# Moving a gate's logarithm and second exponential to VectorE, with new orders of takes, loads and squares

## What was changed

For z takes ScalarE keeps the one exp; VectorE adds 1, takes a reciprocal and multiplies. The takes of a pair are put in another order, with v takes between k, q and z takes, and pair 0's z takes are spread among pair 1's. In layer 0 half of the first tile's squares go to VectorE, the later tiles of x are loaded from GpSimd's queue between the weights, and the products y are issued between the two halves of a pooling group. Ahead of the attention, the order of the squares, the last RMS root and the passes of the takes is changed.

```diff
-REST = [(nm, t) for nm in 'kqvz' for t in range(4)]
+REST = [('k', 0), ('v', 0), ('k', 1), ('k', 2), ('k', 3), ('v', 1), ('q', 0), ('q', 1),
+        ('q', 2), ('v', 2), ('q', 3), ('z', 0), ('z', 1), ('v', 3), ('z', 2), ('z', 3)]
+LOOP0 = [(0, 'z', 0), (1, 'k', 0), (1, 'v', 0), (0, 'z', 1), (1, 'k', 1), (1, 'k', 2), (1, 'v', 1), (0, 'z', 2),
+         (1, 'k', 3), (1, 'q', 0), (1, 'v', 2), (0, 'z', 3), (1, 'q', 1), (1, 'q', 2), (1, 'v', 3), (1, 'q', 3),
+         (1, 'z', 0), (1, 'z', 1), (1, 'z', 2), (1, 'z', 3)]
...
-G_MOVE = (NC_ - 2) * NS + 10
+G_MOVE = (NC_ - 2) * NS + 14
...
-        for tt in range(1, NTT):
-
-            e.wait_ge(d_win[2 * tt + 1], 16)
-            e.dma_start(out=xT[:, tt, :, :], in_=xT_d[tt]).then_inc(d_x[tt], 16)
-
+
+        e.wait_ge(d_win[NC_ - 1], 16)
...
         for c in range(NC_):
+            if c == NC_ - 2:
+                pool_xload(e, 1)
             e.dma_start(out=Win[:, c, :, :, :], in_=awin_d[c]).then_inc(d_win[c], 16)
...
         e.dma_start(out=Wout0[:], in_=awout_d).then_inc(d_wout0, 16)
+        pool_xload(e, 2)
+        pool_xload(e, 3)
...
-        for c in range(NC_):
+        for c in range(0, NC_, 2):
             act_sq(e, 0, c)
...
         if nm == 'z':
-            e.wait_ge(a_f1, a + 1)
-            e.activation(out=lnv[a % 2][:], in_=lnv[a % 2][:], func=AF.Ln, bias=1.0).then_inc(a_f2, 1)
+            return
...
-        e.activation(out=lnv[a % 2][:], in_=lnv[a % 2][:], func=AF.Exp, scale=-1.0 if nm == 'z' else -0.5).then_inc(a_f3, 1)
+        if nm == 'z':
+            return
...
+        for c in range(1, NC_, 2):
+            e.wait_ge(d_x0[c // 2], 16)
+            if c >= 2:
+                e.wait_ge(p_sq, c - 1)
+            e.tensor_tensor(sqb[1][:], xap(c, 0), xap(c, 0), ALU.mult).then_inc(v_sq, 1)
...
+            nadd = dve_front(e, tt, 0, 0, nadd)
+            nadd = dve_front(e, tt, 0, 1, nadd)
             for g in range(4):
-                if g + 1 < 4:
-                    nadd = dve_front(e, tt, g + 1, nadd)
                 if g < 3:
+
+                    nadd = dve_front(e, tt, g + 1, 0, nadd)
                     dve_y0(e, tt, 2 * g)
                     dve_y0(e, tt, 2 * g + 1)
+                    nadd = dve_front(e, tt, g + 1, 1, nadd)
...
+        if nm == 'z':
+
+            e.wait_ge(a_f1, a + 1)
+            nz = 2 * (a - stat_before(t))
+            e.tensor_scalar(lnv[a % 2][:], lnv[a % 2][:], 1.0, 1.0, ALU.add, ALU.mult).then_inc(v_z, 1)
+            e.wait_ge(v_z, nz + 1)
+            e.reciprocal(lnv[a % 2][:], lnv[a % 2][:]).then_inc(v_z, 1)
+            e.wait_ge(v_z, nz + 2)
```

More of the change, by code:

```diff
@@ L43 @@
 FIRST = [('k', 0), ('k', 1), ('q', 0), ('q', 1), ('v', 0), ('v', 1), ('k', 2), ('q', 2), ('v', 2),
-         ('k', 3), ('q', 3), ('v', 3), ('z', 0), ('z', 1), ('z', 2), ('z', 3)]
-REST = [(nm, t) for nm in 'kqvz' for t in range(4)]
-TAKES = [(c, nm, t) for c in range(NC_) for nm, t in (FIRST if c == 0 else REST)]
+         ('k', 3), ('q', 3), ('v', 3)]
+REST = [('k', 0), ('v', 0), ('k', 1), ('k', 2), ('k', 3), ('v', 1), ('q', 0), ('q', 1),
[3 more added lines that the diff above has]
+         (1, 'z', 0), (1, 'z', 1), (1, 'z', 2), (1, 'z', 3)]
+N0 = len(FIRST)
+TAKES = [(0, nm, t) for nm, t in FIRST] + LOOP0 + [(c, nm, t) for c in range(2, NC_) for nm, t in REST]
 take_at = {k: i for i, k in enumerate(TAKES)}
@@ L54 @@
         stat_at[_i] = len(stat_at)
-N0 = 12
 def ready(c, nm):
@@ L103, in fill_step @@
         return N0 + i, 0, 2 if TAKES[N0 + i][1] == 'v' else 1
[L104 to L108, removed]
+    t = N0 + NS + (c - 1) * len(REST)
+    for nm, _ in REST:
+        if i < (2 if nm == 'v' else 1):
+            return t, 3 * i, 1
+        i -= 2 if nm == 'v' else 1
+        t += 1
 def v_taken(n):
@@ L255, in build_program @@
     g_init = sem("g_init")
-    a_sq, p_sq = sem("a_sq"), sem("p_sq")
+    a_sq, v_sq, p_sq = sem("a_sq"), sem("v_sq"), sem("p_sq")
     a_ln, a_rstd = sem("a_ln"), sem("a_rstd")
@@ L263, in build_program @@
     g_w = sem("g_w")
+    v_z = sem("v_z")
     v_vo = sem("v_vo")
@@ L360, in pool_program, with pool_xload @@
                 pool_pload(e, 1, tt + 2)
+    def pool_xload(e, tt):
+        e.dma_start(out=xT[:, tt, :, :], in_=xT_d[tt]).then_inc(d_x[tt], 16)
     def pool_scale(e, r):
@@ L420, in pe_program @@
                 pe_take(e, t, part)
[L421 to L425, removed]
+                if part == 2 and t - 1 in stat_at:
+                    pe_stat(e, t - 1)
+            if 1 <= t <= 4:
+                pe_rms(e, 2 * NTT - 1, 2 * t - 2, 4)
+                pe_rms(e, 2 * NTT - 1, 2 * t - 1, 4)
         e.wait_ge(v_f, N0 - 2)
@@ L467, in pe_rms @@
             e.wait_ge(v_tm, 30)
-        e.wait_ge(a_sq, NC_ * k + c + 1)
+        if k == 0 and c % 2 == 1:
+            e.wait_ge(v_sq, c // 2 + 1)
+        else:
+            e.wait_ge(a_sq, c // 2 + 1 if k == 0 else NC_ * k + c + 1 - NC_ // 2)
         e.matmul(ps[:, bank, :], ond, sqb[c % 2][:], start=(c == 0), stop=(c == NC_ - 1)).then_inc(p_sq, 1)
@@ L544, in pe_take @@
             elif t < N0 + 3:
-                e.wait_ge(a_f2, act_at[FIRST_STAT] + 1)
+                e.wait_ge(a_f2, stat_at[FIRST_STAT] + 1)
             else:
@@ L549, in pe_take @@
                 if t - 2 in stat_at:
-                    e.wait_ge(a_f2, act_at[t - 2] + 1)
+                    e.wait_ge(a_f2, stat_at[t - 2] + 1)
         if nm == 'v':
@@ L687, in act_program @@
         for a in range(len(todo) + 1):
+            gap = a >= 1 and (a == len(todo) or todo[a] > todo[a - 1] + 1)
             if a < 4:
@@ L690, in act_program @@
                 act_sq(e, 2 * NTT - 1, 2 * a + 1)
-            if a == 3:
+            if gap:
+                act_pass2(e, todo[a - 1])
+                act_pass3(e, todo[a - 1])
+            if a == 4:
                 act_rstd(e, 2 * NTT - 1, 4)
@@ L694, in act_program @@
                 act_pass1(e, todo[a])
-            if a >= 1:
+            if a >= 1 and not gap:
                 act_pass2(e, todo[a - 1])
@@ L808, in act_pass2 @@
         if nm == 'z':
-            e.wait_ge(a_f1, a + 1)
-            e.activation(out=lnv[a % 2][:], in_=lnv[a % 2][:], func=AF.Ln, bias=1.0).then_inc(a_f2, 1)
-        else:
[L812 to L818, removed]
+            return
+        e.wait_ge(p_st, stat_at[t] + 1)
+        if a >= 2:
+            e.wait_ge(v_f, take_before(t, 2))
+        else:
+            e.wait_ge(v_xh, NC_ * (NTT + a + 1))
+        e.activation(out=lnv[a % 2][:], in_=ps[:, stat_bank(t), :], func=AF.Ln, bias=EPS).then_inc(a_f2, 1)
     def act_pass3(e, t):
@@ L822, in act_pass3, with stat_before @@
         a = act_at[t]
-        e.wait_ge(a_f2, a + 1)
-        e.activation(out=lnv[a % 2][:], in_=lnv[a % 2][:], func=AF.Exp, scale=-1.0 if nm == 'z' else -0.5).then_inc(a_f3, 1)
+        if nm == 'z':
+            return
+        e.wait_ge(a_f2, stat_at[t] + 1)
+        e.activation(out=lnv[a % 2][:], in_=lnv[a % 2][:], func=AF.Exp, scale=-0.5).then_inc(a_f3, 1)
+    def stat_before(t):
+        return sum(1 for s in stat_at if s < t)
     def take_before(t, back):
@@ L871, in dve_program @@
         for tt in range(NTT):
-            nadd = dve_front(e, tt, 0, nadd)
+            nadd = dve_front(e, tt, 0, 0, nadd)
+            nadd = dve_front(e, tt, 0, 1, nadd)
             for g in range(4):
-                if g + 1 < 4:
-                    nadd = dve_front(e, tt, g + 1, nadd)
                 if g < 3:
+                    nadd = dve_front(e, tt, g + 1, 0, nadd)
                     dve_y0(e, tt, 2 * g)
                     dve_y0(e, tt, 2 * g + 1)
+                    nadd = dve_front(e, tt, g + 1, 1, nadd)
                     if tt > 0:
@@ L950, in dve_xh1, with dve_front @@
         e.tensor_tensor(xh1[:, c, tt * TT:(tt + 1) * TT], xap(c, tt), rstd[NTT + tt], ALU.mult).then_inc(v_xh, 1)
-    def dve_front(e, tt, g, nadd):
+    def dve_front(e, tt, g, cl, nadd):
         w = POOL_W[g]
         L = HALO + TT
[L955 to L972, removed]
-            e.wait_ge(v_add, nadd)
[L975 to L988, removed]
@@ new lines, in dve_front @@
+        c = 2 * g + cl
+        e.wait_ge(a_uz, 16 * tt + 2 * c + 1)
+        if tt > 0:
+            e.wait_ge(v_halo, NC_ * (tt - 1) + c + 1)
+        src = ubuf[:, c, :]
+        step, lo, bi = 1, 0, 0
+        while step < w:
+            lo2 = lo + step
+            dst = sAB[bi]
+            if step > 1:
+                e.wait_ge(v_add, nadd)
+            elif NC_ * tt + c >= 1:
+                e.wait_ge(v_pool, NC_ * tt + c)
+            e.tensor_tensor(dst[:, lo2:L], src[:, lo2:L], src[:, lo2 - step:L - step], ALU.add).then_inc(v_add, 1)
+            nadd += 1
+            src, bi, lo, step = dst[:, :], bi ^ 1, lo2, 2 * step
@@ new lines, in dve_front @@
+        e.wait_ge(v_add, nadd)
+        if tt > 0 or g >= 2:
+            t2, g2 = (tt, g - 2) if g >= 2 else (tt - 1, g + 2)
+            e.wait_ge(p_om, om_at['m', t2, 2 * g2 + 1] + 1)
```

(15 more changed lines are left out.)

## What the kernel has to compute

```python
# layer 0
h = rms_norm(x, a_norm);  u, z = split(h @ w_in)          # 8 chunks of 128 channels each
pooled = trailing_means(u, windows 2/4/8/16) - u
x = x + ((pooled @ w_group) * scale * silu(z)) @ w_out
x = x + (p0 @ ple_w0) * sigmoid(x @ gate0)
# layer 1, 16 heads of 64 (8 pairs of heads)
k, v = split(rms_norm(x, kv_norm) @ w_kv);  k = head_rms_norm(k)
q, z = split(rms_norm(x, b_norm) @ b_w_in); q = head_rms_norm(q)
o = stick_breaking_attention(q, k, v)                     # strictly causal
x = x + (o * silu(z)) @ b_w_out
x = x + (p1 @ ple_w1) * sigmoid(x @ gate1)
```

## Baseline

| quantity | value |
|---|---|
| median of 3 runs | 1226.52 us |
| profiled execution, its own time | 1226.75 us |
| its span on the slowest core | 1225.7 us |
| busy TensorE / VectorE / ScalarE / GpSimd | 88% / 76% / 72% / 14% |
| chain that ended last: PE / ACT / issue / DVE / DMA | 49% / 19% / 13% / 12% / 4% |
| granted TensorE clock of the eight cores | 0.974 to 0.977 |

### Profiler output for the unedited kernel

The page is one execution under the profiler, slowest core; times in us unless marked ns, Lnnn a source line. Parts: engine busy times, 40 slices in busy tenths (PEclk is TensorE's granted clock), DMA queues, the critical chain, the costliest instruction groups (busy, mean ns, idle before and its releaser), DMA issues.

```text
span 1225.7 us, 21960 instructions; the slowest of 8 cores (1219.2 to 1225.7 us)
## 1 busy us (share of the span) xinstructions
PE 1075.9 (88%) x5888; PEld 444.5 (36%) x5888; DVE 937.4 (76%) x1208; ACT 881.6 (72%) x1215; POOL 173.1 (14%) x221
## 2 busy tenths in 40 slices
PE   4779898999878999889889889889889887998997
PEld 1324343443343343333333333333333332333443
DVE  3666776423547999999999999999999998994332
ACT  3243232347658999999999999999999998885223
POOL 2004555355400000000000000000000000001335
PEclk9989998999999999999999999999999997998999
DMA  8996667720000000000000000000000004501223
GB/s 160 240 203 165 166 162 170 161 56 10 1 23 13 17 11 18 10 10 18 10 10 18 10 10 19 10 10 19 10 10 10 1 2 69 95 1 35 78 74 116
DMA packets 67334, 68.36 MB, mean 56 GB/s; under 512 B 38672, under 2 KB 55056, under 8 KB 66320
## 3 DMA queue, kind: packets, MB, share of 16 engines
q1 hardware_dynamic: 63472, 50.35, 15.0%
q0 software_dynamic: 3312, 16.25, 8.3%
q10 hardware_dynamic: 432, 0.35, 0.1%
HBM read 66.41 MB, written 16.78 MB: 68 GB/s over the span
## 4 chain that ended last, share of the span: by engine, by line
PE 49%; ACT 19%; issue 13%; DVE 12%; DMA 4%; POOL 1%; ACTq 1%; DVEq 0%; SPq 0%; POOLq 0%
PE ps L529 8%; ACT E L839 8%; PE ps L558 6%; PE ps L483 5%; PE ps L607 5%; PE ps L624 5%; PE ps L593 4%; PE ps L649 4%; ACT spb L846 4%; PE ps L509 4%; DMA Win<-a_w_in 3%; ACT lnv L824 3%; PE ps L611 3%; DVE ab L1081 2%; PE ps L526 2%
## 5 line engine op out<-in xcount | busy, mean ns | idle before, releaser
L839 ACT ACTIVATE E<-ps 128x1024 f32<-128x1024 f32 (+1 forms) x320 | 306.6, 958 | 16.9 <-PE ps L611 12.0
L1071 DVE SCALAR_TENSOR_TENSOR E<-E,U 128x1024 f32<-128x1024 f32 (+1 forms) x160 | 178.4, 1115 | 18.6 <-ACT E L839 5.1
L846 ACT ACTIVATE spb<-E 128x1024 bf16<-128x1024 f32 (+1 forms) x160 | 159.3, 996 | 18.8 <-DVE E L1071 17.0
L607 PE MATMUL ps<-QT,KT 64*128 64x512 bf16 (+1 forms) x640 | 120.6, 368 | 42.4 <-ACT E L839 38.0
L483 PE MATMUL ps<-xh,Win 128*128 128x512 bf16 x512 | 122.5, 394 | 18.3 <-DVE xh L944 8.9
L649 PE MATMUL ps<-ab,Vt 128*64 128x512 bf16 (+1 forms) x704 | 125.7, 369 | 2.7 <-DVE ab L1081 2.1
L624 PE MATMUL ps<-spb,cstb 128*128 128x256 bf16 (+1 forms) x384 | 89.7, 329 | 35.8 <-ACT spb L846 32.3
L1065 DVE TENSOR_SCALAR U<-E 128x1024 f32<-128x1024 f32 (+1 forms) x160 | 101.0, 631 | 2.8 <-ACT E L839 2.8
L350 POOL DMA_DIRECT2D xh<-b_w_out x1 | 0.6, 567 | 696.0 <-PE ps L649 696.0
L368 POOL TENSOR_SCALAR wsb<-wst,vecs_sb 128x256 bf16<-128x256 f32 x128 | 75.0, 589 | 150.3 <-DMA wst<-w_kv 108.6
L1081 DVE SCALAR_TENSOR_TENSOR ab<-E,gb_y 128x1024 bf16<-128x1024 f32 x65 | 79.4, 1222 | 15.6 <-ACT gb_y L861 14.6
(11 more groups left out here) (100 smaller groups left out, 1762.7 us busy)
## 6 DMA issues: line engine op xcount, KB each, us to landing
wst<-w_kv SPq DMA_DIRECT2D x64, 128.0 KB, 3.2
wst<-b_w_in SPq DMA_DIRECT2D x64, 128.0 KB, 3.0
outT<-xT_sb SPq DMA_DIRECT2D x32, 256.0 KB, 2.2
xT_sb<-xT SPq DMA_DIRECT2D x3, 2048.0 KB, 16.2
Win<-a_w_in POOLq DMA_DIRECT2D x8, 512.0 KB, 20.3
xT_sb<-xT SPq DMA_DIRECT2D x4, 512.0 KB, 9.6
Wout<-a_w_out POOLq DMA_DIRECT2D x1, 2048.0 KB, 58.7
Wgate<-ple_gate_w POOLq DMA_DIRECT2D x1, 2048.0 KB, 76.4
```

The source lines that it names most:

```text
L607: ins = e.matmul(ps[:, h, lo:TT], KT2[c % 2][p0:p0 + 64, sk * 256 + par:sk * 256 + 256:2], QT2[c % 2][p0:p0 + 64, qt * TT + lo:(qt + 1) * ...
L839: e.activation(out=dst[:, :, lo:TT], in_=ps[:, 0:2, lo:TT], func=AF.Exp).then_inc(a_e, 1)
L846: e.activation(out=spb[n % 2][:, :, lo:TT], in_=E1[n % 2][:, :, lo:TT], func=AF.Ln).then_inc(a_sp, 1)
L1071: e.scalar_tensor_tensor(E1[n % 2][:, :, lo:TT], E1[n % 2][:, :, lo:TT], 1.0, U0[:, :, lo:TT], ALU.add, ALU.mult).then_inc(v_p, 1)
```

## Measured

Change in run time: +9.5%.

The changed kernel takes 1345.29 us in the median of its runs, against 1226.52 us; the ratio is 1.0946, with a 95% interval of 1.0898 to 1.0994. Some runs here had cores at a lower granted clock and took longer (of this kernel's five, 1387.8 and 1409.7 us); the ratios leave those out, and the experiments are judged by their attention stage, in which the cores of one kernel agree within 3 us. The profiled execution took 1345.29 us, its slowest core 1344.2 us.

A forecast was written before the change was run, and what follows sets the result against it. VectorE and ScalarE were taken to bind the attention together, by turns. From 1226.5 us, about 2 for the attention and 3 to 4 for layer 0 came off, giving about 1221 us, range 1206 to 1250.

The forecast's parts named there:

- the price of the reciprocal: Attention's z takes on VectorE: assumed between the 0.42 us add and 0.68 us product, so 0.84 to 1.10 us per take.
- The other side of the prediction: Attention's reciprocal makes eight passes, 3.4 us; 32 z takes add 121 us, ending near 1315 us; all slower outcomes 0.41.
- Idle time as room: Attention, per pair of heads: VectorE's 4.3 to 4.5 us of idle takes the added 3.4 to 4.4 us.
- no net change: Attention: no net change to 1 us off a pair of heads at best, say 0 to 6 us in all.
- Relief of ScalarE: Attention's 32 z takes: two ScalarE passes removed, 1.3 us together each, paying only where ScalarE binds.
- The orders of the takes: Attention: v takes between the others even out the turns in which VectorE and ScalarE bind; no size of its own.
- Layer 0: Start of the kernel: shorter squares' chain and x loads behind most of Win return 2 to 5 us, summed as 3 to 4.
- Halving the squares' chain: Layer 0, eight squares in a row within the first scaled x's 18.3 us wait; with the x loads, 2 to 5 us.

## Review

### Why the prediction was wrong

The main cause: a reciprocal of 128x512 f32 holds VectorE for 3.35 us, and 32 of them, 107.3 us, sit in a stage in which VectorE has no time to give. With the 32 adds (13.5 us) they are 120.8 of the 125 us by which the attention grew. With the gate alone put back on ScalarE the attention took 728.1 us, against 732.5 before and 857.5 with the whole change; with the gate alone moved to VectorE it took 861.0; with a short add in the reciprocal's place, 752.2.

- **The step that failed: the price of the reciprocal.** The sum put the reciprocal between two rows of the kernel before, an add at 0.42 us and a product at 0.68 us, because no row stood for it. It measured 3.353 us. A new kind of operation was priced by its shape; its neighbours' rows say nothing about how many passes it makes. The other side of the prediction, eight passes of the add, 3.4 us, was right within 2%, but the forecast did not follow it: all slower outcomes together had a chance of 0.41. The Trainium skill, VectorE: DVE Perf Modes, section "First, the fixed hardware budget", says that the reciprocal is an iterative divide with a repeat count of eight. The trace agrees as far as it goes: 3353 ns against 421 for the add is a factor of 8.0; what the engine does inside the reciprocal no run here shows.
- **Idle time as room.** The prediction let 4.3 to 4.5 us of VectorE's idle per pair of heads take the new work, some 35 us in all, and so put the bad case at 1315 us. Almost none was taken: VectorE's idle in the attention was 43 us before and 47 after. With a short add in the reciprocal's place, VectorE was busy 25.1 us longer than with the gate on ScalarE, and the stage was 24.1 us longer. So "no net change" in the attention would have failed at the assumed price too: the stage was 752 us, against 732 before. A total near 1221 us would then have come out all the same (that kernel's four quicker cores span 1221.5 to 1230.5 us), but by luck, since the work ahead of the attention gave back more than forecast. The gate steps were already packed: in one of 5.21 us VectorE stood still for 0.5. From 420 to 1000 us of the kernel before no gap ahead of a VectorE operation is longer than 0.7 us; the idle is spread over the steps, between operations that depend on each other or on ScalarE.
- **Relief of ScalarE.** Two ScalarE passes a gate did go: ScalarE was busy 661 us in the attention and no longer 690. They bought nothing: ScalarE then stood waiting for VectorE's products, 3.1 us in a gate step. With a short add in the reciprocal's place ScalarE was 24.4 us less busy than with the gate on it, and the stage still grew by what VectorE got.
- **The orders of the takes.** The 0 to 6 us of gain that the prediction saw in the attention were the net of the gate and the orders, and no share was named for the orders. With the gate put back on ScalarE and all else as changed, the attention was 4.3 to 8.8 us shorter by core (728.1 against 732.5 us on core 5). That the orders help was right; that their gain would be the net of the whole was not.
- **Layer 0.** It was given 3 to 4 us. The last Win matmul came at 204 to 210 us on the eight cores and no longer at 217 to 223, about 13 us earlier, so the direction was right and the size too small. The mechanism was half right. TensorE's waits for Win fell from 8.5 to 0.6 us on core 5 and from 6.7 to 2.1 on core 1. Halving the squares' chain gave nothing: a pair of squares on two engines still came every 1.45 us, as ScalarE's square waited 0.8 us each time for TensorE to have read the one before. A part that the prediction put at nothing, the products y issued between the halves of a pooling group, went with a fall of TensorE's waits for y from 9.3 to 1.6 us on core 1, less 4.7 us of new waits for the pooled means. The parts of layer 0 were not run one by one, so how the 13 us divide stays open. On the slowest core, core 1, 9.5 of its 12.1 us were lost again ahead of the attention; TensorE waited 6.3 us there for the embedding's input. The first score matmul came 2.6 us earlier on core 1, against 20 on core 5. With the gate put back, the kernel ran in 1206.8 us at best, 17 us under the best run of the kernel before beside it.

### What to carry to other kernels

An operation without a row of its own has no price yet: bound it by the number of passes that it may make, not by the shape of its neighbours, and measure it alone first. Where two engines are both over 90% busy, moving work from one to the other can cost its full length on the receiver, as it did here; take the idle of the very step that receives it, not the average of the stage. A bundle should be split before it is judged: here one part cost 128 to 129 us of attention and hid 17 us of gain in the others.

### What the runs showed of the hardware

- A 128x512 f32 reciprocal on VectorE took 3353 ns in each of three kernels that had it, at both places in the step that were tried.
- The loss is a little more than VectorE's busy time: with the 32 reciprocals replaced by short adds, 94.8 us less of VectorE's time gave 105.3 us back. TensorE's granted clock in the attention was 0.97 without the reciprocals and 0.90 with them. In one gate step of core 1 TensorE stood still for 3.49 us, and the pair of value matmuls behind that took 0.64 us, against 0.41 for the same pair 4 us earlier. The stretches around it (length, busy times of the five engines, granted clock, DMA):

```profile
675.00:678.50 3.50, 0.07 (x2) 0.00 (x0) 3.40 (x4) 0.64 (x1) 0.00 (x0) 1.00 0.00 0
678.50:680.00 1.50, 1.45 (x9) 0.93 (x10) 1.40 (x2) 1.02 (x1) 0.00 (x0) 0.51 0.02 5
680.00:681.20 1.20, 1.20 (x7) 0.62 (x5) 1.20 (x2) 0.71 (x1) 0.00 (x0) 0.50 0.00 0
681.20:682.00 0.80, 0.80 (x7) 0.30 (x6) 0.70 (x3) 0.35 (x1) 0.00 (x0) 0.54 0.00 0
682.00:683.60 1.60, 1.46 (x11) 0.47 (x9) 1.60 (x1) 1.57 (x2) 0.00 (x0) 1.00 0.00 0
```

Behind the standstill the clock was at its lower level, 1.2 GHz, and from 682 us at 2.4 GHz again. Whether the slower TensorE makes up the 10 us was not tried.
